# A hybrid decoder step on one core: the sample tile merged and routed first, the prompt's merge moved between the expert gathers

## The chip, the core and the metric

The kernel runs on one core of one Trainium2 chip. Its time is the device time of one execution, in microseconds (us); the smaller, the better. A core has five engines that run their own instruction streams side by side and meet at semaphores: TensorE (PE, matmuls and transposes into eight PSUM banks; its weight loads are listed as PEld), VectorE (DVE), ScalarE (ACT), GpSimd (POOL) and SyncE (SP). Sixteen DMA engines move data between HBM and the core's SBUF; SP and POOL issue the transfers here.

## The reference

One layer of a decoder for 272 prompt rows (16 meta tokens and 256 tokens) and 32 sample rows (8 sequences of 4 tokens), in float32. Both groups share the weights.

```python
h = rms_norm(xp, g_norm_mix)
qa, ka, va, qb, kb, vb, gb, ld, ga, gbr = mixer_inputs(h, pos, w_in, w_gate_up, b_gate)
ya = swa_prompt(qa, ka, va, attn_sinks)          # windowed attention, 8 heads of 64
o, s_fin = gla_chunked(qb, kb, vb, ld, s0)       # gated linear attention, 4 heads
yb = gla_output(o, gb, g_gla_norm)
m = sigmoid(ga) * (ya @ w_branch_a) + sigmoid(gbr) * (yb @ w_branch_b)
xp = xp + m @ w_out
xp = xp + peer(rms_norm(xp, g_norm_ffn), w_peer_q, peer_sub_keys, peer_u, peer_v)
...
def peer(h, w_q, sub_keys, u, v):                # 8 heads, 2 x 128 keys each
    q = (h @ w_q).reshape(T, 8, 2, 64)
    s = einsum('thcd,hcnd->thcn', q, sub_keys)
    sv, si = top_k(s, 16)                        # the best 16 of each half
    ...                                          # of 16 x 16 sums the best 16: eidx, weights wts
    act = gelu(einsum('thkd,td->thk', u[eidx], h))
    return einsum('thk,thkd->td', wts * act, v[eidx])
```

The same is done for the sample rows, with the cached keys and the cached state in place of earlier tokens. For each of the 288 rows that matter here (256 prompt rows and 32 sample rows), 8 heads pick 16 experts each: 36,864 pairs of rows `u[e]`, `v[e]` of 1024 numbers each. `u` and `v` stand side by side in one table, 8 KB a pair.

## The kernel before

The rows stand in three tiles: A and B (128 prompt rows each) and C (32 sample rows and the 16 meta rows). C comes first wherever one tile must (`ORDER`). The work is written out by hand in two parts.

**Up to the first gather.** `psum_jobs` lists the pieces that TensorE fills into the eight PSUM banks, in order, with the engine that drains each ("v" VectorE, "a" ScalarE). `open_` waits until the bank's last content is drained, `close` says that it is filled, `need` waits until a named job is drained. First come the projections of `w_in`, then attention, then the linear attention. Weights come in `UNITS` of 2 MB into the three slots of `ring`, each when the unit three places earlier has been used. `attend` turns the probabilities (`pT`), multiplies them with the values (L644, L646), and turns the result (`yaT`). `first_gate` (through `cols_of`, L539) computes one eighth of `ga` for all 288 rows.

Then comes a loop over eight blocks of 128 output columns, for all three tiles at once: the branch product `za` (L753), the second gate `gr` (L539), the branch product `zb` (L759), and in the first four blocks `us`, the sample's state update (L767); VectorE multiplies and adds (L1455 is one of these) and also builds `vblk` for `us`. Behind the loop TensorE computes the sample's part of `w_out` (`woC`, on four groups of 32 lanes, `quarters_of`, L791), the peer queries `pqC` (L791), their turned form and the key scores `psC` (L827). The prompt tiles' `w_out` (L775, 32 instructions a tile) follows `psC`, apart from half of tile A's, which stands ahead of it. Meanwhile VectorE does the routing of the sample tile (`route_step`, 14 steps: best 16 of each half, best 16 sums, expert numbers; L1532 to L1602), and TensorE spreads the outcome into lists (`spread_lists`, job `list0`, L835).

**The gathers.** There are 9 units of 32 gathers (`TILE_OF`: unit 0 is tile C, 1 to 4 are tile A, 5 to 8 tile B). A gather (POOL, `gather`, L487) fetches 128 pairs, 1.05 MB, into one of 8 buffers `uv` (`NS`), as soon as the gather 8 places earlier has been combined. For each gather q:

- TensorE spreads the rows that belong to it over the 128 lanes (`spread_rows`, L895: two matmuls of 512 columns), two gathers ahead;
- VectorE multiplies them with the `u` halves and sums (`dot`, L1653);
- ScalarE applies gelu, the weight, and places it in a 128 x 32 matrix `wz` (`weigh`, L1131 to L1138, three steps);
- TensorE adds the weighted `v` halves to the tile's sums (`combine`, L914: four matmuls of 256 columns), which frees the buffer.

The queries, scores and lists of the next units are `work` of the table `WORK`: each entry names a job, the engine that drains it, the gather behind whose `combine` TensorE runs it, and its PSUM bank. VectorE does one `route_step` behind each `dot`; the rows of tiles A and B are normed, turned and scored for unit 1 while the first gathers are on their way.

Of the kernel before, what the change touches and what calls it, by code (L numbers as in the profile page):

```python
# [41 lines left out]
NO = 288  # L42
TILES = (A, B, C)
# [62 lines left out]
def psum_jobs():  # L106


    jobs = [("gvecT", "v")]
    jobs += [(f"hT{t}.{half}", "v") for t in (A, B) for half in range(2)] + [("kv0", "a")]  # L110
    jobs += [("hT2.0", "v"), ("hT2.1", "v"), ("kv1", "a"), ("kv2", "a"), ("lrT", "v")]
    jobs += [(f"qc{j}", "a") for j in range(AG)]
    jobs += [(f"q{t}", "a") for t in TILES]
    jobs += [(f"vbT{h}", "a") for h in range(BH)] + [("ld0", "v"), ("ld1", "v")]
    jobs += [(f"kT{t}", "v") for t in TILES] + [(f"qT{t}", "a") for t in TILES]
    jobs += [(f"gb{h}", "v") for h in range(BH)] + [(f"vb{t}", "a") for t in TILES]
    jobs += [("kb0", "v"), ("kb1", "v"), ("qb0", "v"), ("qb1", "v")]
    jobs += [(f"scA.{j}", "v") for j in range(AG)]
    jobs += [("kcT0", "a"), ("kcT1", "a"), ("ga0", "a"), ("ss0", "v"), ("ss1", "v")]
    jobs += [(f"pTA.{i}", "a") for i in range(4)] + [("ga1", "a"), ("pvA", "v"), ("yaT0", "a")]  # L120
    jobs += [(f"scB.{j}", "v") for j in range(AG)]
    jobs += [("spT0", "v"), ("spT1", "v"), ("ga2", "a"), ("spv0", "v"), ("spv1", "v"), ("soT0", "v"), ("soT1", "v")]
    jobs += [(f"pTB.{i}", "a") for i in range(4)] + [("ga3", "a"), ("pvB", "v"), ("yaT1", "a")]
    jobs += [(f"keT{t}", "a") for t in TILES] + [(f"AT{t}", "v") for t in TILES]
    jobs += [(f"up{n}", "v") for n in range(5)]
    jobs += [(f"o{t}", "v") for t in TILES] + [("ga4", "a")]
    for t in TILES:
        jobs += [(f"ybT{t}", "v"), (f"ga{5 + t}", "a")]
    for m in range(KT):
        jobs += [(f"za{m}", "v"), (f"gr{m}", "a"), (f"zb{m}", "v")]  # L130
        jobs += [(f"us{m}.{x}", "v") for x in range(2) if m < BH]
    jobs += [("woC", "v"), ("kk0", "v"), ("kk1", "v"), ("sqC", "v"), (f"wo0.{A}", "v"), ("hTC", "v"), ("pqC", "a"),
             ("pqTC", "a"), ("psC", "a"), (f"wo1.{A}", "v"), (f"wo0.{B}", "v"), (f"wo1.{B}", "v"), ("list0", "v")]
    jobs += [(f"h2T{A}.{half}", "a") for half in range(2)] + [("pq1", "a"), ("ps1", "a")]
    jobs += [(f"h2T{B}.{half}", "a") for half in range(2)]
    return jobs
# [4 lines left out]
DRAINS = {"v": [n for n, e in JOBS if e == "v"], "a": [n for n, e in JOBS if e == "a"]}  # L141
ORDINAL = {n: i + 1 for e in "va" for i, n in enumerate(DRAINS[e])}
# [17 lines left out]
def prepare_at(n):  # L160

    return GROUPS // 2 * (n - 1)


WORK = [("pq2", "a", 4, 5), ("ps2", "a", 8, 6), ("list1", "v", 15, 5), ("pq3", "a", 20, 6), ("ps3", "a", 24, 5),
        ("list2", "v", 31, 7), ("fq0", "v", 36, 4)]
for _n in range(4, N_UNITS):
    WORK += [(f"pq{_n}", "a", prepare_at(_n - 1) + 6, 5), (f"ps{_n}", "a", prepare_at(_n - 1) + 10, 4),
             (f"list{_n - 1}", "v", prepare_at(_n - 1) + 15, 5)]
WORK += [("list8", "v", prepare_at(8) + 15, 4), ("fq1", "v", 5 * GROUPS + 5, 6), ("fq2", "v", NQ, 0)]  # L170
WORK_AT = {w[0]: i for i, w in enumerate(WORK)}
WORK_Q = {w[2]: w[0] for w in WORK}
WORK_DRAINS = {e: [w[0] for w in WORK if w[1] == e] for e in "va"}
WORK_ORDINAL = {n: i + 1 for e in "va" for i, n in enumerate(WORK_DRAINS[e])}


def hybrid_step(nc, x_prompt, x_sample, cache_k, cache_v, state_gla, meta_tokens, g_mix, w_in, w_gate_up, b_gate,
                sinks, g_gla, w_a, w_b, w_out, g_ffn, w_pq, sub_keys, peer_uv, g_final, cst_in,
                y_prompt, y_sample, nk_prompt, nv_prompt, ns_prompt, nk_sample, nv_sample, ns_sample):
    with ExitStack() as ctx:  # L180
# [12 lines left out]
        def sem(name):  # L193
# [27 lines left out]
        (kc,), _ = place(at, ("kc", [P, DEC_B, P]))
        (st,), at = place(at, ("st", [P, 5, 2, BV]))
        (hrow, xc), _ = place(at, ("hrow", [P, 3, D]), ("xc", [P, D]))
        (ropet, so, sm, pT), _ = place(at, ("ropet", [P, 10, 2 * ROPE]), ("so", [P, 2, P]), ("sm", [P, AH, 256]),
                                       ("pT", [P, AH, 2, P]))
        (qsz, vblk, yb, sga), _ = place(at, ("qsz", [P, BH, DEC_B, SAMP]), ("vblk", [SAMP, DEC_B, BV]),
                                        ("yb", [P, 3, 512]), ("sga", [P, 2, NT]))

# [4 lines left out]
        (hlc, hiq, loq, qpc, pqc, h2q), _ = place(mt_at + row_bytes([P, KT, NT]), ("hlc", [P, D], F32R), ("hiq", [P, 256], F32R),  # L233
                                   ("loq", [P, 256], F32R), ("qpc", [P, 2, P]), ("pqc", [P, 256]), ("h2q", [P, 256]))
        (uv0, uv1, uv2, uv3, uv4, wq1, h2, kbd), at = place(
            room_at, *((f"uv{s}", [P, 2 * D]) for s in range(5)), ("wq1", [P, KT, 512]), ("h2", [P, 2, D]),
            ("kbd", [P, PH, 2 * PK]))
        (qp, htc, sc, less, sv, si, sif, cand, cand2, fv, fpos, fij, fijf, pick, eij, rt, wsum,
         lists, idx, wT, e8, dots, acts, junk, *wz), at = place(
            at, ("qp", [P, 2, 2, P]), ("htc", [P, KT, SAMP]),  # L240
            ("sc", [P, 2, 2, 2 * PK]), ("less", [P, 2, 2, PK]), ("sv", [P, 2, 2, TOPK]), ("si", [P, 2, 2, TOPK], U32),
            ("sif", [P, 2, TOPK]), ("cand", [P, 2, TOPK * TOPK]), ("cand2", [P, 2, TOPK * TOPK]),
            ("fv", [P, 2, TOPK]), ("fpos", [P, 2, TOPK], U32), ("fij", [P, 2, TOPK], U32), ("fijf", [P, 2, TOPK]),
            ("pick", [P, 2, TOPK, TOPK]), ("eij", [P, 2, TOPK]), ("rt", [P, 4, TOPK]), ("wsum", [P, 2, 2]),
            ("lists", [P, 4, 8, TOPK]), ("idx", [P, N_UNITS, GROUPS], I32), ("wT", [P, N_UNITS, GROUPS]),
            ("e8", [P, 8, P], F32R), ("dots", [P, NS]), ("acts", [P, 2, NS]), ("junk", [P, 4, 256]),
            *((f"wz{s}", [P, 32]) for s in range(NS)))
# [21 lines left out]
        unit_landed = [sem(f"unit_landed{s}") for s in range(RING)]  # L269
        quarters_landed, keys_landed, wq1_landed, e8_landed = (sem(k) for k in ("quarters_landed", "keys_landed",  # L270
# [1480 lines left out]
```

## Time and profile before

| | |
|---|---|
| median of 3 runs | 1062.86 us (1061.52 to 1063.5) |
| the profiled execution | 1062.72 us, of which its span 1060.4 us |
| busy share of the span | PE 79%, PEld 40%, DVE 56%, ACT 34%, POOL 28% |
| TensorE's granted clock, mean | 0.82 |
| DMA | 343.24 MB in the span, mean 324 GB/s |
| of these, the gathers' queue | 306.68 MB, busy 69.2% of the span |

The span is the time from the first to the last instruction that the profile shows; the device time has 2.3 us more around it. A busy share is a mean over stages that have different limits, so it says little by itself: the slices of the span and the table by stretches, further down, show which stretch is limited by what. The granted clock is the share of TensorE's full clock, so 1.00 is 2.4 GHz and 0.5 is 1.2 GHz; a value between is a mixture of the two over the stretch.

### The profile page before, as it was taken

The numbers are of one execution on the slowest core, as the hardware profiler recorded it, in microseconds if no ns is written. First come the engines' busy times: TensorE is split into PE (matmuls) and PEld (weight loads), VectorE is DVE, ScalarE is ACT, GpSimd is POOL, SyncE is SP. The second block draws the span as 40 slices with busy tenths as digits, with TensorE's granted clock in tenths as the row PEclk, the third lists the DMA queues.
The fourth block names the chain that finished last, engine by engine and source line by source line (L and its number), as shares of the span: only waits on it lengthen the run. The fifth ranks groups of instructions, "written<-read, shape, count | busy, mean of one in ns | idle before, by whom it ended". The sixth has DMA issues, their size and how long they took to land.

```text
span 1060.4 us, 13823 instructions
## 1 busy us (share of the span) xinstructions
PE 841.2 (79%) x4660; PEld 424.4 (40%) x4660; DVE 596.0 (56%) x1472; ACT 363.5 (34%) x1140; POOL 295.4 (28%) x319
## 2 busy tenths in 40 slices
PE   5999899999886787787786787777667766787684
PEld 4677777767534342343342332222222222222221
DVE  2032234332273999999799887455544454455444
ACT  2131322200123434536644434333433333333333
POOL 3100000000105334343334333333333333333330
PEclk9999889999997988986898867667776688667865
DMA  9742211225508999999999999999999999999993
GB/s 324 232 147 80 80 34 47 80 79 170 212 1 327 386 411 417 426 426 426 426 425 427 426 426 427 425 427 428 423 427 426 426 426 427 426 428 426 425 427 117
DMA packets 70762, 343.24 MB, mean 324 GB/s; under 512 B 8947, under 2 KB 22358, under 8 KB 33814
## 3 DMA queue, kind: packets, MB, share of 16 engines
q0 software_dynamic: 42496, 306.68, 69.2%
q1 hardware_dynamic: 28198, 35.70, 10.4%
q8 instruction: 37, 0.61, 0.2%
q14 instruction: 31, 0.25, 0.1%
HBM read 339.83 MB, written 3.54 MB: 324 GB/s over the span
## 4 chain that ended last, share of the span: by engine, by line
DMA 39%; PE 21%; DVE 12%; issue 9%; ACT 3%; POOL 0%; DVEq 0%; POOLq 0%; SPq 0%; ACTq 0%
DMA uv<-in_peer_uv,idx 37%; PE ps L539 4%; DVE uv L1653 4%; PE ps L914 3%; PE ps L895 3%; PE ps L857 2%; PE ps L753 2%; PE ps L759 1%; PE ps L775 1%; DMA wq<-in_w_peer_q 1%; DVE pick L1577 1%; DVE pick L1580 1%; DVE eij L1582 1%; PE ps L767 1%; PE ps L734 1%
## 5 line engine op out<-in xcount | busy, mean ns | idle before, releaser
L1653 DVE CUSTOM_DVE_ANT_0 uv<-ps,uv 128x1024 f32<-128x1024 f32 x288 | 351.4, 1222 | 219.3 <-DMA uv<-in_peer_uv,idx 192.4
L487 POOL DMA_INDIRECT uv<-in_peer_uv,idx x288 | 274.0, 951 | 464.6 <-PE ps L914 394.2
L895 PE MATMUL ps<-hl,e 128*128 128x512 f32 x512 | 245.2, 569 | 130.6 <-DVE dots L1653 130.2
L914 PE MATMUL ps<-uv,wz 128*32 128x256 f32 x2304 | 238.8, 496 | 27.6 <-ACT wz L1138 27.1
L895 PEld LDWEIGHTS ps<-hl,e 128*128 128x128 f32 x512 | 99.2, 242 | 286.3 <-DVE dots L1653 267.7
L1131 ACT ACTIVATE acts<-dots 128x1 f32<-128x1 f32 x288 | 58.5, 203 | 403.4 <-DVE dots L1653 401.5
L539 PE MATMUL ps<-hT,ring 128*128 128x288 f32 (+2 forms) x528 | 134.6, 412 | 0.0
L914 PEld LDWEIGHTS ps<-uv,wz 128*32 128x32 f32 x2304 | 51.2, 123 | 178.9 <-ACT wz L1138 162.1
L539 PEld LDWEIGHTS ps<-hT,ring 128*128 128x128 f32 (+1 forms) x528 | 97.8, 187 | 31.5 <-issue 3.3
L1138 ACT ACTIVATE wz<-cst,acts 128x32 f32<-128x32 f32 x288 | 93.0, 323 | 9.3
L1135 ACT ACTIVATE acts<-acts,wT 128x1 f32<-128x1 f32 x288 | 85.4, 296 | 9.4
L467 POOL MEMSET kbd<- 128x2048 f32 x1 | 1.8, 1805 | 243.7 <-DVE mT L1457 243.7
L895 PE MATMUL ps<-hlc,e 128*128 128x512 f32 x64 | 27.1, 513 | 17.3 <-DVE dots L1653 16.3
L775 PE MATMUL ps<-ring,mT 128*128 128x512 f32 x64 | 28.1, 595 | 0.0
L1455 DVE TENSOR_TENSOR sga<-ps,sga 128x288 f32<-128x288 f32 x8 | 3.7, 457 | 41.5 <-PE ps L759 41.5
L1083 ACT ACTIVATE sga<-ps 128x288 f32<-128x288 f32 x8 | 3.3, 412 | 61.8 <-PE ps L539 61.8
L895 PEld LDWEIGHTS ps<-hlc,e 128*128 128x128 f32 x64 | 11.5, 220 | 32.0 <-DVE dots L1653 29.8
L1653 DVE DVE_READ_ACCUMULATOR2_ANT dots<- 128x1 f32 x288 | 24.0, 83 | 0.0
L857 PE MATMUL ps<-hT,ring 128*128 128x128 f32 x128 | 19.3, 322 | 0.8 <-ACT hT L963 0.8
L857 PEld LDWEIGHTS ps<-hT,ring 128*128 128x128 f32 x128 | 18.6, 235 | 2.8 <-issue 1.6
L775 PEld LDWEIGHTS ps<-ring,mT 128*128 128x128 f32 x64 | 11.9, 190 | 14.3 <-issue 14.3
L753 PE MATMUL ps<-yaT,ring 128*128 128x288 f32 x64 | 17.2, 412 | 0.0
(300 smaller groups left out, 743.3 us busy)
## 6 DMA issues: line engine op xcount, KB each, us to landing
ring<-in_w_in SPq DMA_DIRECT2D x6, 2048.0 KB, 10.1
ring<-in_w_in SPq DMA_DIRECT2D x5, 1024.0 KB, 5.3
uv<-in_peer_uv,idx POOLq DMA_INDIRECT x288, 15.1
ring<-in_w_out SPq DMA_DIRECT2D x2, 2048.0 KB, 8.1
ring<-in_w_branch_a SPq DMA_DIRECT2D x8, 256.0 KB, 6.3
ring<-in_w_branch_b SPq DMA_DIRECT2D x4, 512.0 KB, 6.9
ring<-in_w_peer_q SPq DMA_DIRECT2D x1, 2048.0 KB, 8.7
wq<-in_w_peer_q SPq DMA_DIRECT2D x1, 2048.0 KB, 13.5
```

The source lines that it names most:

```text
L487: pool.indirect_dma_start(uv[s][:, :], None, peer_uv, bass.IndirectOffsetOnAxis(ap=idx[:, u, at:at + 1], axis=0)).then_inc(uv_landed[s], 16)
L539: ins = pe.matmul(bank[0:n, 0:width], w[:, k, c0:c0 + n], hT[:, k, 0:width], start=(k == 0), stop=(k == KT - 1))
L734: ins = pe.matmul(bank[0:SAMP, cols], qsz[:, h, b, :], s0[:, h // 2, b, :], start=False, stop=(b == DEC_B - 1))
L753: ins = pe.matmul(bank[:, 0:NO], w[:, j, 256 + c0:256 + c0 + P], yaT[:, j, 0:NO], start=(j == 0), stop=(j == 3))
L775: ins = pe.matmul(bank, mT[:, k, COL[t]:COL[t] + P], w[:, k, :], start=(k == 0), stop=(k == KT - 1))
L857: ins = pe.matmul(bank[:, hh * P:hh * P + P], w[:, k, c0:c0 + P], hT[:, k, COL[t]:COL[t] + P], start=(k == 0), stop=(k == KT - 1))
L895: ins = pe.matmul(out, e8[:, v, :], rows[:, cols], start=True, stop=True)
L914: ins = pe.matmul(ps[32 * c:32 * c + 32, bank, c0:c0 + 256], wz[s][:, :], uv[s][:, D + 256 * c:D + 256 * c + 256], start=opens, stop=True, ...
L1131: act.activation(acts[:, 0, s:s + 1], dots[:, s:s + 1], ACT.Gelu).then_inc(gelu_done, 1)
L1135: act.activation(acts[:, 1, s:s + 1], acts[:, 0, s:s + 1], ACT.Copy, scale=wT[:, u, at:at + 1]).then_inc(factored, 1)
L1138: act.activation(wz[s][:, :], C_("slots")[:, 32 * (g % 4):32 * (g % 4) + 32], ACT.Copy, scale=acts[:, 1, s:s + 1]).then_inc(wz_ready, 1)
L1653: dve.tensor_tensor_reduce(u, rows, u, 1.0, 0.0, ALU.mult, ALU.add, dots[:, s:s + 1]).then_inc(dotted, 1)
```

## The change

The change keeps the arithmetic, except for the order in which the softmax's share is applied, and rearranges who does what when.

- **The sample tile goes alone.** Gates, branch products and merge of tile C are computed with the tile's 32 rows on four groups of 32 lanes (`cga`, `cgr`, `cza`, `czb`, merged in `mq` and turned as `mTq`); its state product `o2` uses four lane groups too. All gate groups of the prompt are 256 columns wide in place of 288 (`AB`).
- **The prompt's merge moves.** Second gates `gr0` to `gr3` stand ahead of `psC`, `gr4` to `gr7` and the branch products 0 to 2 behind it and ahead of `list0`. Branch products 3 to 7, all of `w_out` for A and B (in quarters, `wA0` to `wB3`), the turning of the normed rows (`hA`, `hB`) and `pq1`, `ps1`, `list1` become entries of `WORK`.
- **The value product is transposed.** In `attend` the values are the weights and `pT` is the moving operand (512 columns); the softmax's share is multiplied into the probabilities on VectorE before they are turned (`scaled`), and the turning of the result is gone.
- **`vblk`** is built on POOL, still in one buffer.
- **Weights** have seven slots: the three of the ring and four `tslot`s in memory of the first stage. Both halves of `w_out` are read a second time (`wo0b`, `wo1b`), and `g_norm_ffn` is loaded late.
- **The gathers** use four buffers up to gather 64 (`WIDER`), then eight.
- **Spreads are shared.** `pick_of` reorders the gathers of a unit so that neighbours need the same spread rows: one spread serves 8 gathers of tile C and 2 of the others (`SHARED`), 132 spreads in place of 288.
- Unit 1 is routed at gathers 19 to 30 and listed at 31, unit 2 from gather 38 on, each later unit 16 gathers after the one before.

```diff
-UNITS += [("ga0", "ga3"), ("ga1", "ga7")] + [(f"mix{_i}", f"zb{2 * _i + 1}") for _i in range(4)]
-UNITS += [("wo0", "wo0.1"), ("wo1", "wo1.1"), ("wq0", None)]
+UNITS = [("kv", 0, None), ("q", 1, None), ("vb", 2, None), ("gb", 0, "lrT"), ("qkb", 1, "qc3"), ("ga0", 2, "vbT3"),
+         ("ga1", 0, "gb3"), ("gr0", 1, "qb1"), ("gr1", 2, "ga3"), ("wa", 3, "pvB"), ("wb", 4, "pvB"), ("wo0", 0, "ga7"),
+         ("wo1", 5, "o2"), ("wq0", 6, "o1"), ("wq1", 0, "woC"), ("wo0b", 2, "gr7"), ("wo1b", 3, "za7")]
...
+WIDER = 64
+def slot_of(q):
+    return q % 4 if q < WIDER else q % NS
...
+for _m in range(3, KT):
+    WORK += [(f"za{_m}", "v", 2 * _m - 6, 2 * _m - 6, 5 + (2 * _m - 6) % 3),
...
-    jobs += [(f"h2T{A}.{half}", "a") for half in range(2)] + [("pq1", "a"), ("ps1", "a")]
...
@@ tensor engine, attend @@
-                for h in range(AH):
-                    c0 = 640 + (h // AG) * AD
-                    first, second = (A, C) if t == A else (A, B)
-                    n = ROWS[second]
-                    pe.matmul(bank[:, h * AD:h * AD + AD], pT[:, h, 0, :], qkv[:, first, c0:c0 + AD],
-                              start=True, stop=False)
-                    ins = pe.matmul(bank[:, h * AD:h * AD + AD], pT[0:n, h, 1, :], qkv[0:n, second, c0:c0 + AD],
-                                    start=False, stop=True)
...
+                for i, second in enumerate((A, C if t == A else B)):
+                    n = P if i == 0 else ROWS[second]
+                    for g in range(AKV):
+                        c0 = 640 + g * AD
+                        ins = pe.matmul(bank[g * AD:g * AD + AD, :], qkv[0:n, second, c0:c0 + AD],
+                                        pT[0:n, AG * g:AG * g + AG, i, :], start=(i == 0), stop=(i == 1))
...
@@ tensor engine, the loop over the gathers @@
-                if q + 2 < NQ:
-                    spread_rows(q + 2)
+                if q + 2 in SPREADS:
+                    spread_rows(SPREADS.index(q + 2))
                 combine(q)
-                if q in WORK_Q:
-                    work(WORK_Q[q])
+                for job in work_from(q):
+                    work(job)
...
@@ gpsimd @@
+            for m in range(BH):
+                if m:
+                    pool.wait_ge(filled, AT[f"us{m - 1}.1"] + 1)
+                    pool.wait_ge(vblk_ready, m)
...
+            pool.wait_ge(mixer_out, 16 * N_MIX_OUT)
+            pool.memset(kbd[:, :, :], 0.0).then_inc(zeroed, 1)
...
-                if q >= NS:
-                    pool.wait_ge(combined, q - NS + 1)
+                if BEFORE[q] is not None:
+                    pool.wait_ge(combined, BEFORE[q] + 1)
...
@@ vector engine, the loop over the gathers @@
                 dot(q)
...
+                for job in work_until("v", q):
+                    drain_work(job, q)
+                if q == 14:
+                    row_mean(1, A)
...
+                routing(q)
```

What this does to the order of instructions shows at three places. The first is TensorE from the sample's key scores to the list (names: `kbd` the keys, `qpc` the sample's queries, `mT` the merged rows, `lists` the routed lists, `tslot` the branch weights, `yaT` and `ybT` the two branches' rows). Before:

```order
L820 MATMUL ps<-cst,pqc 128x128 x2
L827 MATMUL ps<-kbd,qpc 32x256 x8
L775 MATMUL ps<-ring,mT 128x512 x24
L835 MATMUL ps<-cst,lists 128x16 x4
L845 MATMUL ps<-cst,h_121 128x128 x8
```

After:

```order
L908 MATMUL ps<-cst,pqc 128x128 x2
L620 MATMUL ps<-hT,ring 128x256 x8
L916 MATMUL ps<-kbd,qpc 32x256 x8
L620 MATMUL ps<-hT,ring 128x256 x32
L724 MATMUL ps<-yaT,tslot_143 128x256 x4
L724 MATMUL ps<-ybT,tslot_144 128x256 x4
L724 MATMUL ps<-yaT,tslot_143 128x256 x4
L724 MATMUL ps<-ybT,tslot_144 128x256 x4
L724 MATMUL ps<-yaT,tslot_143 128x256 x4
L724 MATMUL ps<-ybT,tslot_144 128x256 x4
L929 MATMUL ps<-cst,lists 128x16 x4
```

The 24 instructions of `w_out` between the scores (L827, now L916) and the list (L835, now L929) are gone; four second gates and six branch products stand there.

The second place is TensorE at the first gathers (L895, now L969, is the spread of a gather's rows, L914, now L992, the combine; `wz` are the weights, `uv` the gathered rows). Before:

```order
L895 MATMUL ps<-hlc,e_143 128x512 x6
L914 MATMUL ps<-uv_115,wz_147 32x256 x4
L895 MATMUL ps<-hlc,e_143 128x512 x2
L914 MATMUL ps<-uv_116,wz_148 32x256 x4
L895 MATMUL ps<-hlc,e_143 128x512 x2
L914 MATMUL ps<-uv_117,wz_149 32x256 x4
```

After:

```order
L969 MATMUL ps<-hlc,e_122 128x512 x2
L992 MATMUL ps<-uv_147,wz 32x256 x4
L724 MATMUL ps<-yaT,tslot_143 128x256 x4
L992 MATMUL ps<-uv_148,wz 32x256 x4
L724 MATMUL ps<-ybT,tslot_144 128x256 x4
L992 MATMUL ps<-uv_149,wz 32x256 x4
L724 MATMUL ps<-yaT,tslot_143 128x256 x4
L992 MATMUL ps<-uv_150,wz 32x256 x4
L724 MATMUL ps<-ybT,tslot_144 128x256 x4
```

A branch product (L724) now stands behind each combine of the first ten gathers, and the spreads between them are gone.

The third place is VectorE at the same gathers (L1653, now L1782, is the dot; the name in brackets is the semaphore that a row waits for; `work_filled` counts the finished entries of `WORK`). Before:

```order
L1653 ISA uv_118,dots<-ps,uv_118 128x1024 [waits uv_landed3,spread]
L1653 ISA dots 128x1
L1538 MAX sv<-less 128x8 [waits v_step] x4
L1653 ISA uv_119,dots<-ps,uv_119 128x1024 [waits uv_landed4,spread]
L1653 ISA dots 128x1
```

After:

```order
L1782 ISA uv_147,dots<-ps,uv_147 128x1024 [waits uv_landed0,spread]
L1782 ISA dots 128x1
L1632 TENSOR_TENSOR mT<-ps,mT 128x256 [waits work_filled]
L1782 ISA uv_148,dots<-ps,uv_148 128x1024 [waits uv_landed1,spread]
L1782 ISA dots 128x1
L1633 TENSOR_TENSOR sgb<-ps,sgb 128x256 [waits work_filled]
L1637 TENSOR_TENSOR mT<-mT,sgb 128x256 [waits work_drained_v]
```

Before, a step of the routing stood between two dots, and waited for VectorE's own results only; now a merge stands there that waits for TensorE's branch product of the same gather.

## Rows read from the trace of the kernel before

**Rows 1.** The page, part 2: bandwidth in 40 slices of the span.

```profile
GB/s 324 232 147 80 80 34 47 80 79 170 212 1 327 386 411 417 426 426 426 426 425 427 426 426 427 425 427 428 423 427 426 426 426 427 426 428 426 425 427 117
```

**Rows 2.** Stretches: busy us of PE, PEld, DVE, ACT, POOL; clock, DMA share, GB/s.

```profile
200.00:273.00 73.00, 72.02 (x279) 51.81 (x277) 21.12 (x37) 7.11 (x11) 0.00 (x0) 1.00 0.42 132
320.00:340.00 20.00, 12.70 (x52) 10.21 (x50) 3.63 (x10) 7.42 (x14) 10.30 (x11) 0.67 0.98 399
318.00:492.00 174.00, 130.52 (x852) 64.52 (x856) 146.97 (x430) 76.74 (x226) 70.72 (x74) 0.83 0.98 401
492.00:1046.00 554.00, 416.86 (x2388) 148.30 (x2388) 339.96 (x747) 215.10 (x733) 207.00 (x219) 0.74 1.00 422
```

**Rows 3.** The dot's line, 337:492 and 492:1061: ns, min/median/max, first and last start.

```profile
L1653 DVE CUSTOM_DVE_ANT_0 uv<-ps,uv x64: 1204/1219/1226, 338.0 to 490.6; 128x1024 f32<-128x1024 f32 x64
...
L1653 DVE CUSTOM_DVE_ANT_0 uv<-ps,uv x224: 1206/1225/1226, 492.0 to 1046.3; 128x1024 f32<-128x1024 f32 x112
```

**Rows 4.** The gather's line: ns and starts, and time to landing.

```profile
L487 POOL DMA_INDIRECT uv<-in_peer_uv,idx x288: 942/947/1618, 317.6 to 1030.9; - x144
...
DMA to landing us min/median/max: 5.7/15.1/17.6
```

**Rows 5.** The chain of waits, 200 to 320: start, us, engine, line, instructions.

```profile
201.52 1.94 PE ps L753 x8
203.46 3.88 PE ps L539 x16
...
209.28 1.91 PE ps L767 x4
...
287.17 3.69 PE ps L791 x64
...
293.41 13.95 PE ps L775 x32
...
315.46 1.05 PE ps L835 x8
```

**Rows 6.** Groups of instructions: count | busy us, mean ns | idle before, releaser.

```profile
L734 PE MATMUL ps<-s,qsz 128*32 128x128 f32 x64 | 7.7, 274 | 0.0
L646 PE MATMUL ps<-qkv,pT 48*128 48x64 f32 (+1 forms) x32 | 7.6, 323 | 0.0
L644 PE MATMUL ps<-qkv,pT 128*128 128x64 f32 x32 | 7.4, 319 | 0.0
...
L1455 DVE TENSOR_TENSOR sga<-ps,sga 128x288 f32<-128x288 f32 x8 | 3.7, 457 | 41.5 <-PE ps L759 41.5
...
L1497 DVE TENSOR_TENSOR x<-x,ps 128x512 f32<-128x512 f32 x4 | 2.7, 685 | 3.4 <-PE ps L775 3.4
```

**Rows 7.** The timeline of POOL: start, us, instruction.

```profile
284.43 0.72 POOL L494 TENSOR_TENSOR loq<-h2q,hiq 128x256 fp32r<-128x256 f32 x1
```

**Rows 8.** The timeline of DVE, first and last step of the sample's routing.

```profile
294.10 0.87 DVE L1532 MAX8 sv<-sc 128x8 f32<-128x128 f32 x4 [8.12 <-ACT sc L963]
...
314.62 0.69 DVE L1602 TENSOR_TENSOR lists<-rt,cst 128x512 f32<-128x512 f32 x1
```

**Rows 9.** The timeline around 765: idle time before, and releaser, in brackets.

```profile
763.55 1.23 DVE L1653 CUSTOM_DVE_ANT_0 uv<-ps,uv 128x1024 f32<-128x1024 f32 x1 [1.56 <-DMA uv<-in_peer_uv,idx]
...
765.75 0.64 PE L914 MATMUL ps<-uv,wz 128*32 128x256 f32 x8 [0.18 <-ACT wz L1138]
...
767.23 0.95 POOL L487 DMA_INDIRECT uv<-in_peer_uv,idx  x1 [1.85 <-PE ps L914]
...
768.79 1.08 PE L914 MATMUL ps<-uv,wz 128*32 128x256 f32 x8
```

**Rows 10.** The chain of waits over the whole span, three of its rows.

```profile
321.15 6.48 PE ps L857 x32
...
330.97 1.28 ACT L1101
...
349.03 3.77 PE ps L857 x32
```

More of the change, by code:

```diff
@@ L42 @@
 NO = 288
+AB = 256
 TILES = (A, B, C)
@@ L157 @@
 SUM_BANK = {C: 4, A: 6, B: 4}
[L160 to L170, printed above, removed]
+WIDER = 64
@@ new lines, with route_at @@
+SPREAD_OF = [sum(p <= q for p in SPREADS) - 1 for q in range(NQ)]
+def route_at(n):
+    return 19 if n == 1 else 38 + 16 * (n - 2)
+WORK = []
+for _m in range(3, KT):
+    WORK += [(f"za{_m}", "v", 2 * _m - 6, 2 * _m - 6, 5 + (2 * _m - 6) % 3),
+             (f"zb{_m}", "v", 2 * _m - 5, 2 * _m - 5, 5 + (2 * _m - 5) % 3)]
+WORK += [(f"wA{_i}", "v", 10 + _i, 10 + _i, 5 + (10 + _i) % 3) for _i in range(4)]
+WORK += [("hA0", "a", 16, 16, 7), ("hA1", "a", 16, 16, 5), ("pq1", "a", 17, 17, 6), ("ps1", "a", 19, 19, 7),
+         ("list1", "v", 31, 31, 5), ("pq2", "a", 33, 33, 5), ("ps2", "a", 35, 35, 5), ("fq0", "v", 36, 37, 4)]
@@ L221, in hybrid_step @@
[L221 to L227, printed above, removed]
+        (junk,), _ = place(at - 4096, ("junk", [P, 4, 256]))
@@ L235, in hybrid_step @@
[L235 to L247, printed above, removed]
@@ L714, in _ @@
                 close(ins)
+            bank = open_("o2")
+            need(pe, "AT2")
+            pe.wait_ge(qsz_ready, 1)
+            for h in range(BH):
+                lanes = slice(SAMP * h, SAMP * h + SAMP)
+                pe.matmul(bank[lanes, 0:BV], ats[:, h, :], vb[0:SAMP, C, h * BV:h * BV + BV], start=True, stop=False)
+            for b in range(DEC_B):
+                for h in range(BH):
+                    lanes = slice(SAMP * h, SAMP * h + SAMP)
+                    ins = pe.matmul(bank[lanes, 0:BV], qsz[:, h, b, :], s0[:, h // 2, b, :],
+                                    start=False, stop=(b == DEC_B - 1))
+            close(ins)
+            first_gate(6)
+            bank = open_("ybT2")
+            need(pe, "o2")
+            close(pe.transpose(bank[:, 0:P], ybq[:, :], ident))
+            first_gate(7)
+            quarters_of("gr", "cgr", hT[:, :, 256:NO])
+            need(pe, "soT1", "ybT2")
+            branch_quarters("wa", "cza", yaT)
+            branch_quarters("wb", "czb", ybT)
             for t in (A, B):
@@ L874, in _ @@
[L874 to L888 removed]
+            need(pe, *(DRAINS[e][-1] for e in "vax"))
@@ new lines, in _ @@
+            job = "ybT2"
+            bank = drains(job)[:, 0:P].rearrange("p (j r) -> p j r", j=BH)
+            release(dve.tensor_tensor(ybT[:, :, 256:NO], bank, gate[:, :, 256:NO], ALU.mult), job)
+            need(dve, job)
+            dve.engine_nop().then_inc(decayed, 1)
+            need(dve, "cga")
+            job = "cza"
+            bank = drains(job)
+            release(dve.tensor_tensor(mq[:, :], bank[:, 0:256], sgq[:, 0, :], ALU.mult), job)
+            job = "czb"
+            bank = drains(job)
@@ new lines, in routing @@
+            def routing(q):
+                if 19 <= q < 31:
+                    first = q - 19 + (q > 24) + (q > 29)
+                    if q == 19:
+                        work_need(dve, "ps1")
+                    for step in range(first, first + 1 + (q in (24, 29))):
+                        route_step(1, step)
+                for n in range(2, N_UNITS):
+                    if 0 <= q - route_at(n) < 14:
+                        if q == route_at(n):
+                            work_need(dve, f"ps{n}")
+                        route_step(n, q - route_at(n))
```

892 lines of the change are left out of this document (488 added, 404 removed).

## The prediction

> **What bounds the kernel now.** I read the page's slices first. The first third of the span moves 1 to 327 GB/s, the rest a flat 425 or so [rows 1]. The table by stretches says what that flat part is: from 492 to 1046 us the DMA engines are busy all the time at 422 GB/s, while VectorE and ScalarE are not full [rows 2]. It is the 288 gathers of expert rows, 1.05 MB each (128 rows of 8 KB). The line of the dot product counts them: dots 0 to 63 start between 338.0 and 490.6, dots 64 to 287 between 492.0 and 1046.3 [rows 3]. The second part costs (1046.3 - 492.0) / 223 = 2.486 us a gather, which is 1.05 MB at the rate of the wires. Behind the last dot come 1060.4 - 1046.3 = 14.1 us. So the time is "start of dot 64" + 554.3 + 14.1, that is 492.0 + 568.4 = 1060.4 us of span. The profiled execution took 1062.72 us, 2.3 more than its span, and the median of the three runs is 1062.86: I add 2.3 and take it for the median.
>
> Neither the change's spreads nor its other savings touch the 568.4: TensorE and VectorE have room there [rows 2]. I leave it as it is, and ask where dot 64 starts.
>
> **Part 1: the way to the first gather gets shorter.** Before, the first gather goes out at 317.6 [rows 4], right behind the list matmul at 315.46, which waits for the routing of the sample tile, which waits for psC, the sample's key scores, over at 293.41 [rows 5]. TensorE runs without a gap through the merge loop ahead of that, at the full clock [rows 2, 5], so its instructions add up.
> Taken off this way: sixteen branch products of 1.94 (L753 and L759): 31.0. Four of eight second gates, which go behind psC, 4 x 3.88: 15.5. Half of tile A's w_out work, 16 of the 32 instructions of 13.95: 7.0. Twelve gate groups of 256 in place of 288 columns, 12 x 3.88 / 9: 5.2 [rows 5]. The value product, 7.4 + 7.6 us before [rows 6], becomes 16 instructions of 512 columns at 13.95 / 32 = 0.44, so 7.0, or 3.5 if its two halves of 64 lanes run side by side, as the four lane groups of L791 do (64 instructions in 3.69 [rows 5]); I take 3.5, which saves 11.5. The sample's state product, 7.7 [rows 6], is also put on four lane groups: saves 0 to 5.8; I take 5.8 for the same reason. Sum: 76.0.
> Added: two quarter-wise gates (cga, cgr) like L791, 2 x 3.69, and two branch products half as long (cza, czb), 3.7: 11.1 [rows 5]. The masks vblk move to GpSimd, with one buffer, so that three of the four state updates wait for it: 0.72 us for 256 elements [rows 7] makes 2.9 for 1024, against 1.91 of matmul to hide it [rows 5]; between 0 and 8.6, I take 8. The probabilities are scaled on VectorE ahead of the transposes (1408 and 2048 elements, 1.7 and 2.4 us at the dot's 1.22 per 1024 [rows 3]), partly under cga: 0 to 8 with the sample's own norm, I take 4. Sum: 23.
> psC is over 53 us earlier. Behind it stand four gates (13.8) and six branch products (10.3), 24 us of TensorE ahead of the list; routing itself is shorter than that: 21.2 us from its first to its last instruction before [rows 8], with three of the four w_out adds and their waits in it [rows 6]. Before, the list came 22.0 after psC, so 2 are given back. First gather: 317.6 - 53 + 2 = 267; the fastest landing is 5.7 after its issue [rows 4], so dot 0 starts at about 272 in place of 338.0. I allow 10 on either side. That is a gain of 66 us at this point.
>
> **Part 2: the first 64 gathers get slower.** Here I expect all of the gain to go, and more. One turn, from the rows around 765 us [rows 9]: dot starts 763.55, its combine starts 765.75, so 2.20; combine 0.64 with TensorE at 2.4 GHz, 1.08 at 1.2 GHz; 0.84 more until GpSimd issues the next gather into this buffer. Before, up to eight buffers hide this. The change has four until gather 64.
> The heavier point is order. Gathers 0 to 9 each carry one branch product: TensorE runs it behind the combine of the same gather, and VectorE drains it between the dot of this gather and the next. So nothing overlaps: dot, three ScalarE steps, combine, branch product, merge, next dot. Queued behind that wait on VectorE is the next dot, and for it wait ScalarE, the combine, and GpSimd's next gather. Price at the upper clock: 2.20 + 0.64 + 1.72 (1.94 x 8 / 9 [rows 5]) + 0.2 of signals + 0.46 for the merge (L1455 [rows 6]) = 5.2, and 0.46 more for every second: 54.5 for ten. At the lower clock combine and product double: 76.
> Gathers 10 to 13 carry a quarter of w_out each, 16 instructions of 0.22: 2.20 + 0.64 + 3.49 + 0.66 = 7.0, or 10.9: 28 to 44 for four.
> Gathers 14 to 18, up to the first routing step: square, root with two table loads of 1.28 [rows 10], norm, eight transposes, pq1 (3.77, or 6.48 at the lower clock [rows 10]), ps1, and ScalarE's copies of each, in one row with six dots of 1.31: 22 to 27.
> Gathers 19 to 30: twelve dots of 1.31 and fourteen routing steps of together 17.6 (the 21.2 of [rows 8] less three adds and their waits): 32 to 36, VectorE alone.
> Gather 31: its list comes only behind its own combine, and gather 32 needs that list. The queue runs dry: 2.20 + 0.64 + 1.05 (list [rows 5]) + 0.3 + 0.84 + 5.7 = 10.7; 10.5 to 12.
> Dot 0 to dot 32: 147 with the upper clock throughout, 195 with the lower; the middle is 171. Before, half of 152.6 [rows 3].
> Dots 32 to 64 by the same prices: 32 to 36 with pq2 and ps2 held by ScalarE's copies 18 to 20; 37 to 40, tile B's four quarters as above with three routing steps and a root between, 34.5 to 51; 41 to 52, twelve dots, eleven routing steps, the norm, 35.5 to 39; 53 to 63, eleven dots, ten steps, the subtraction of the low halves, 28 to 31. Sum 116 to 141, middle 128.
> The 4 MB of w_out that are read a second time, and g_ffn, fall into this half-empty stretch and cost nothing; in a full one they would cost 4.7 MB / 426 GB/s = 11 us. The shared spreads save TensorE 156 pairs of matmuls, nearly all where it waits anyway: nothing.
>
> **Which clock.** In the table by stretches TensorE's granted clock is 1.00 in the merge loop, 0.83 in the first gathers, 0.74 later and 0.67 at 320 to 340, where it waits for others between pieces [rows 2]: about half of the time at either level where it is used in pieces. In the new stretch it has 2.4 us of work in 5.2, so I take the middle. The Trainium skill ("TensorE: Matmul & The Clock Gate", part 1) states it as a rule: the gated, slow state is the default, and only activity lifts it. The row at 320 to 340 agrees. By that rule the new stretch would be at 1.2 GHz throughout, and the sums 195 and 141: this is the third rival below.
>
> **The sum.** Dot 64: 272 + 171 + 128 = 571. Span: 571 + 568.4 = 1139.4. Time: 1142 us, 7.4% slower.
>
> **Rivals.**
> A. Upper clock throughout: 272 + 147 + 116 + 568.4 + 2.3 = 1106.
> B. Lower clock throughout: 272 + 195 + 141 + 568.4 + 2.3 = 1179.
> C, the one on the other side: four buffers keep the wires full. A buffer's turn is 1.31 + 0.89 + 1.08 + 0.84 = 4.1, with 5.7 to land 9.8 us for four gathers, 2.46 each, just the pace of the wires. Then dot 64 is at 272 + 64 x 2.46 + 8 (the dry queue at gather 32) = 437, and the time 1008. For it: before, the first 64 dots went at 2.42 each with routing between them [rows 3]. Against it: the wait for a product that stands behind the same gather's combine. It decides at (492 - 272) / 64 = 3.44 us a gather: below that the kernel gets faster. The Trainium skill ("DMA: Bandwidth & Descriptors", Anatomy of one DMA) gives 2.0 us and bytes / 436 GB/s, an estimate of 4.4 us for 1.05 MB; by it four buffers would have room, 8.5 us for four gathers. The shortest landing here is 5.7, so this trace leaves them none.
> D. The change does not bring the first gather forward, because something else holds psC: GpSimd clears kbd only when the sample state is written out, and the weights of both halves must have landed in their slots. With dot 0 at 338.0 again: 1142 + 66 = 1208.
>
> **Chances.** The forecast 0.48, A 0.18, B 0.17, C 0.07, D 0.05, and 0.05 for an end between A and C. The range takes in A and B with the front's 10 us: 1096 to 1180. Within 0.2% of before, about what a measurement of this kernel tells apart, would be chance: 0.02. Faster 0.08, slower 0.90.
>
> **What would show it.** Right: first gather at 257 to 277; 64 dots that take about 300 us in place of 154, at some 225 GB/s; VectorE idle ahead of the merges with the branch product as the releaser; a gap of over 10 us at dot 32; 2.48 us a gather from dot 64 on. Wrong: a slice of the first 64 gathers at over 400 GB/s (C), a first gather after 290 (D), or a pace after dot 64 other than 2.46 to 2.50, which would mean that the 568.4 does not carry over.

## The result and the profile after

The changed kernel takes 1132.18 us (median of 4 runs, 1127.84 to 1136.44) against 1062.19 us: a ratio of 1.066, with a 95% interval of 1.0639 to 1.0681. The forecast was 1142, with a range of 1096 to 1180. The profiled execution took 1127.84 us, the shortest of the four and 1.8 more than its span of 1126.0; the steps below are compared with this span.

The page of the changed kernel, part 2, bandwidth and granted clock in 40 slices of 28.15 us each; the first gather goes out in the tenth:

```profile
PEclk9999999797679656985657667675565555555555
GB/s 313 249 81 150 1 225 271 90 75 224 150 242 150 236 287 228 228 243 322 340 419 427 427 426 426 426 426 426 427 423 427 427 427 426 427 427 426 425 428 145
```

The slices 10 to 20 move 150 to 340 GB/s, where the kernel before had 386 to 428 from its slice 14 on, but for the last [rows 1]. From slice 21 on the two are alike. The dot's line of the changed kernel, gathers 0 to 63 and 64 to 287, as [rows 3]:

```profile
L1782 DVE CUSTOM_DVE_ANT_0 uv<-ps,uv x64: 1202/1222/1226, 263.1 to 551.0; 128x1024 f32<-128x1024 f32 x64
...
L1782 DVE CUSTOM_DVE_ANT_0 uv<-ps,uv x224: 1202/1225/1226, 553.4 to 1112.2; 128x1024 f32<-128x1024 f32 x112
```

Dot 0 starts 75 us earlier than before (263.1 against 338.0), dot 64 starts 61 us later (553.4 against 492.0). So the first 64 gathers take 290.3 us in place of 154.0: 75 us were gained ahead of them, and 136 are lost in them. The table by stretches of the changed kernel (columns as in [rows 2]) tells where:

```profile
core 0: us, PE busy (x) PEld busy (x) DVE busy (x) ACT busy (x) POOL busy (x), PEclk, DMA share, GB/s
...
263.10:333.00 69.90, 42.54 (x162) 25.76 (x162) 17.79 (x36) 8.19 (x30) 9.47 (x10) 0.70 0.57 202
333.00:362.30 29.30, 19.25 (x98) 13.75 (x98) 6.34 (x13) 3.27 (x12) 3.79 (x4) 0.94 0.54 186
...
380.40:421.10 40.70, 16.66 (x108) 4.68 (x112) 30.31 (x95) 13.22 (x40) 9.47 (x10) 0.53 0.77 288
421.10:432.90 11.80, 4.85 (x26) 2.44 (x22) 1.58 (x6) 0.82 (x3) 3.79 (x4) 0.50 0.34 114
...
447.60:482.70 35.10, 22.81 (x124) 16.08 (x124) 9.91 (x35) 7.67 (x22) 6.63 (x7) 0.95 0.58 210
...
553.40:1112.20 558.80, 379.81 (x2227) 130.02 (x2230) 362.21 (x846) 220.20 (x740) 209.95 (x221) 0.59 1.00 419
```

In the first row, gathers 0 to 9, no engine is full: VectorE is busy 17.8 of 69.9 us, the DMA engines 57%. Such a row means a chain, in which each engine waits for the next. The timeline of one turn (start, us, engine, instruction; in brackets the idle time before and what ended it) is that chain:

```profile
270.49 1.22 DVE L1782 CUSTOM_DVE_ANT_0 uv<-ps,uv 128x1024 f32<-128x1024 f32 x1
...
272.68 0.64 PE L992 MATMUL ps<-uv,wz 128*32 128x256 f32 x8 [2.57 <-ACT wz L1248]
273.25 3.30 PE L724 MATMUL ps<-ybT,tslot 128*128 128x256 f32 x8
274.16 0.95 POOL L574 DMA_INDIRECT uv<-in_peer_uv,idx  x1 [5.98 <-PE ps L992]
276.59 0.42 DVE L1633 TENSOR_TENSOR sgb<-ps,sgb 128x256 f32<-128x256 f32 x1 [4.88 <-PE ps L724]
277.05 0.42 DVE L1637 TENSOR_TENSOR mT<-mT,sgb 128x256 f32<-128x256 f32 x1
277.39 1.22 DVE L1782 CUSTOM_DVE_ANT_0 uv<-ps,uv 128x1024 f32<-128x1024 f32 x1
```

Dot, combine, branch product, merge, next dot: 6.9 us, and VectorE sits idle 4.88 of them, with the branch product L724 as the releaser. The data of the next gather are not what it waits for: over gathers 0 to 9 VectorE waits 51.9 us for products (27.0 and 24.9, ten times), and for gathered rows only once, 3.0 us ahead of dot 0.

### The profile page after: what moved, and what is told of

Same layout as the page of the kernel before. It is cut to its first block, busy times and chain, and to the rows that moved or that the text cites. A ratio compares the mean times of both kernels' runs of the same rounds, so it can differ in the third digit from the quotient of the medians.

```text
span 1126.0 us, 13626 instructions
## 1 busy us (share of the span) xinstructions
PE 784.5 (70%) x4547; PEld 397.5 (35%) x4547; DVE 593.7 (53%) x1476; ACT 369.1 (33%) x1143; POOL 303.2 (27%) x322
## 3 DMA queue, kind: packets, MB, share of 16 engines
q1 hardware_dynamic: 25126, 40.42, 10.8%
## 4 chain that ended last, share of the span: by engine, by line
DMA 38%; PE 23%; DVE 9%; issue 8%; ACT 7%; POOL 1%; DVEq 0%; POOLq 0%; ACTq 0%
DMA uv<-in_peer_uv,idx 38%; PE ps L992 6%; DVE uv L1782 5%; PE ps L724 4%; PE ps L620 3%; PE ps L1004 3%; PE ps L942 2%; ACT wz L1248 2%; ACT acts L1245 2%; ACT acts L1241 1%; PE ps L880 1%; PE ps L705 1%; PE ps L929 1%; ACT h L1273 1%; POOL vblk L537 1%
## 5 line engine op out<-in xcount | busy, mean ns | idle before, releaser
L992 PE MATMUL ps<-uv,wz 128*32 128x256 f32 x2304 | 283.8, 582 | 304.2 <-ACT wz L1248 303.8
L1782 DVE CUSTOM_DVE_ANT_0 uv<-ps,uv 128x1024 f32<-128x1024 f32 x288 | 351.2, 1222 | 218.8 <-DMA uv<-in_peer_uv,idx 213.0
L992 PEld LDWEIGHTS ps<-uv,wz 128*32 128x32 f32 x2304 | 55.4, 133 | 500.2 <-ACT wz L1248 484.9
L620 PE MATMUL ps<-hT,ring 128*128 128x256 f32 (+3 forms) x528 | 128.6, 402 | 0.0
L969 PE MATMUL ps<-hlb,e 128*128 128x512 f32 x128 | 75.9, 693 | 0.0
L969 PE MATMUL ps<-hla,e 128*128 128x512 f32 x128 | 66.7, 615 | 0.0
L969 PEld LDWEIGHTS ps<-hlb,e 128*128 128x128 f32 x128 | 31.3, 304 | 49.5 <-issue 48.7
L969 PEld LDWEIGHTS ps<-hla,e 128*128 128x128 f32 x128 | 27.6, 266 | 40.2 <-issue 30.3
L1782 DVE DVE_READ_ACCUMULATOR2_ANT dots<- 128x1 f32 x288 | 23.9, 83 | 0.0
L724 PE MATMUL ps<-yaT,tslot 128*128 128x256 f32 x64 | 23.8, 537 | 0.0
L724 PE MATMUL ps<-ybT,tslot 128*128 128x256 f32 x64 | 22.6, 517 | 0.0
L942 PEld LDWEIGHTS ps<-hT,tslot 128*128 128x128 f32 x128 | 19.0, 239 | 2.8 <-issue 2.8
L942 PE MATMUL ps<-hT,tslot 128*128 128x128 f32 x128 | 19.8, 327 | 0.0
```

The lines of the kernel that those rows point to most:

```text
L620: ins = pe.matmul(bank[0:n, 0:width], w[:, k, c0:c0 + n], hT[:, k, 0:width], start=(k == 0), stop=(k == KT - 1))
L724: ins = pe.matmul(out, w[:, j, mt * P:mt * P + P], rows[:, j, 0:AB], start=(j == 0), stop=(j == 3))
L942: ins = pe.matmul(bank[:, hh * P:hh * P + P], w[:, k, c0:c0 + P], hT[:, k, COL[t]:COL[t] + P], start=(k == 0), stop=(k == KT - 1))
L969: ins = pe.matmul(ps[:, 2 * (k % 2) + n, :], e8[:, v, :], rows[:, cols], start=True, stop=True)
L992: ins = pe.matmul(ps[32 * c:32 * c + 32, bank, c0:c0 + 256], wz[q % NS], uv[s][:, D + 256 * c:D + 256 * c + 256], start=opens, stop=True, ...
L1782: dve.tensor_tensor_reduce(u, rows, u, 1.0, 0.0, ALU.mult, ALU.add, dots[:, s:s + 1]).then_inc(dotted, 1)
```

## The experiments

**Later drains.** VectorE takes a product behind the next dot, so that TensorE computes it while that dot runs (of a row's numbers, the first is the gather behind whose combine TensorE runs the job, the second the gather behind whose dot VectorE drains it):

```diff
-    WORK += [(f"za{_m}", "v", 2 * _m - 6, 2 * _m - 6, 5 + (2 * _m - 6) % 3),
-             (f"zb{_m}", "v", 2 * _m - 5, 2 * _m - 5, 5 + (2 * _m - 5) % 3)]
+    WORK += [(f"za{_m}", "v", 2 * _m - 6, 2 * _m - 5, 5 + (2 * _m - 6) % 3),
+             (f"zb{_m}", "v", 2 * _m - 5, 2 * _m - 4, 5 + (2 * _m - 5) % 3)]
...   (wA and wB likewise)
```

> Edit: of the changed kernel, VectorE takes each branch product and each quarter of w_out behind the dot of the next gather and not of the same one. Theory S (the row dot, combine, product, merge, next dot is what makes the first gathers slow): gathers 0 to 13 take 40 to 64 us in place of 99, gathers 37 to 40 12 to 20 in place of 35; the time falls by 45 to 75, to 1057 to 1087. Rival F (four buffers are too few, whatever the order): the gathers only wait for their data instead, less than 15 us are gained, the time stays above 1115.

Measured: 1072.32 us (1069.75 to 1076.39), 59.9 less. Gathers 0 to 13 take 53.6 us in place of 99.2, gathers 37 to 40 18.2 in place of 35.1. The stretch of gathers 0 to 12 in this kernel's table:

```profile
263.10:304.30 41.20, 36.89 (x218) 23.90 (x218) 22.13 (x43) 10.64 (x39) 11.32 (x12) 0.92 0.99 386
```

Not one instruction was taken away. TensorE is now busy 36.9 of 41.2 us, the DMA engines 99%, and the granted clock is 0.92 in place of 0.70 to 0.94, which shortens the products themselves: the timeline of this kernel has

```profile
276.21 2.00 PE L724 MATMUL ps<-ybT,tslot 128*128 128x256 f32 x8
```

where the turn above has 3.30. So the gain of 45.6 us at gathers 0 to 13 has two parts, the overlap and the faster products, which this run doesn't separate; ten products 1.3 shorter would be 13 us, an estimate from these two rows. Theory S holds, rival F falls. A new wait shows at gather 13, in the same timeline:

```profile
310.88 5.43 PE L1004 MATMUL ps<-tslot,mT 128*128 128x256 f32 x16 [6.37 <-DMA tslot<-in_w_out]
```

This is the second read of `w_out`, of which the prediction said that it costs nothing in a half-empty stretch. The stretch is no longer half empty, and the read comes late (18.8 us from issue to landing, against 11.2 in the changed kernel).

**Four buffers alone.** The kernel before, with the changed kernel's four buffers up to gather 64:

```diff
+def slot_of(q):
+    return q % 4 if q < WIDER else q % NS
...
-                if q >= NS:
-                    pool.wait_ge(combined, q - NS + 1)
+                if BEFORE[q] is not None:
+                    pool.wait_ge(combined, BEFORE[q] + 1)
```

> Edit: the kernel before, with four buffers up to gather 64 and eight from there, as in the changed kernel; nothing else. Theory S: four buffers alone cost something, since a gather lands 5.3 us or more after its issue and its buffer is held 4 us longer: 2.5 to 3.1 us a gather in place of 2.42, so 5 to 45 us, time 1067 to 1107. Rival F: four buffers are the main cause, dots 0 to 64 take 260 us or more, time over 1165. A third possibility, rival C of the prediction: the wires stay full with four, time 1062.

Measured: 1112.05 us (1110.26 to 1113.89), a ratio of 1.0475 (1.0458 to 1.0493), 49.9 more than before. Its dots 0 to 63, and its table for the same stretch:

```profile
L1663 DVE CUSTOM_DVE_ANT_0 uv<-ps,uv x64: 1203/1225/1225, 338.6 to 535.2; 128x1024 f32<-128x1024 f32 x64
```

```profile
338.60:538.20 199.60, 146.63 (x815) 65.43 (x814) 147.20 (x426) 70.00 (x217) 62.34 (x65) 0.69 0.88 324
```

64 gathers take 199.6 us, 3.12 each, at 324 GB/s, where eight buffers gave 401 [rows 2]. The time is 5 us over the upper end of theory S and far from F, and it closes the prediction's rival C: in this kernel four buffers do not keep the wires full. The estimate of 4.4 us for a landing, by the Trainium skill ("DMA: Bandwidth & Descriptors", Anatomy of one DMA), on which room for four rested, is under the shortest landing of the changed kernel too, 5.3 us.

**Eight buffers from gather 44.** `WIDER = 44` in place of 64 in the changed kernel.

> Edit: of the changed kernel, eight buffers from gather 44 on in place of 64 (the memory is free then). If four buffers cost time where routing stands between the dots: dots 44 to 64 take 50 to 54 us in place of 61, and the stretch from dot 64 to the last dot 554 in place of 559: 8 to 16 us less, 1116 to 1124. If they don't: within 4 us of the changed kernel, 1128 to 1136.

Measured: 1116.07 us (1112.88 to 1116.72), 16.1 less. In this kernel dots 44 to 64 take 50.5 us (493.3 to 543.8) in place of 61.3 (492.2 to 553.4), and from dot 64 to the last dot pass 553.4 us (543.8 to 1097.2) in place of 558.8. Both parts came as expected: 10.8 and 5.4. The second part belongs to a term of the prediction, the 568.4 behind dot 64. A kernel that reaches gather 64 with only four gathers on their way has fewer in store there, which fits it but isn't shown apart from it. Its size varies: over the runs below and above the same 224 gathers take 556.3 to 559.7 us where four buffers last up to gather 64, and 553.2 to 555.1 with eight from gather 44 on.

**Each gather its own spread.** `SHARED = [1] * NQ`, with the second spread issued ahead of the loop.

> Edit: of the changed kernel, each gather has its own spread again (288 in place of 132); the order of the gathers stays. Theory N (the prediction's): TensorE has room for it, the time stays within 5 us. Rival K: the additional work lifts TensorE's granted clock, which was 0.70 at gathers 0 to 9 and 0.59 behind dot 64; then combines and products there run at 2.4 GHz more often, the ten turns take 55 to 62 us in place of 70, and the time falls by 8 to 20. A second rival: the spread stands ahead of the combine and delays it, 0.4 us a gather in the first 64, the time rises by 10 to 25.

Measured: 1129.89 us (1125.17 to 1133.11), the same within the runs' scatter. The table of this kernel for gathers 0 to 9 and behind gather 64:

```profile
264.10:331.80 67.70, 47.26 (x180) 27.00 (x180) 17.75 (x35) 8.18 (x30) 9.43 (x10) 0.76 0.57 205
...
552.90:1109.00 556.10, 411.94 (x2428) 150.26 (x2426) 362.01 (x845) 220.26 (x740) 210.50 (x221) 0.78 1.00 421
```

The clock does rise, from 0.70 to 0.76 and, behind gather 64, from 0.59 to 0.78; a combine instruction there has a median of 404 ns in place of 634. The time does not follow: behind gather 64 the wires set the pace, and the ten turns take 67.7 us, where rival K would have needed 55 to 62. Nor do the added spreads delay the first 64 gathers, as the second rival had it (288.8 us in place of 290.3). So sharing the spreads takes 624 instructions away (13,626 in place of 14,250), lets TensorE's clock fall, and is worth nothing either way.

**Both.** The later drains and eight buffers from gather 44.

> Edit: of the changed kernel, both the later drains (by one gather) and eight buffers from gather 44 on. If the two causes are separate, their gains add up: 1132 - 60 - 16 = 1056, within 4. If the later drains already took what the wider queue gives (both only fill the wires), the gain of the second shrinks to under 6: 1066 or more.

Measured: 1055.39 us over 10 runs (1053.95 to 1064.58), ratio to before 0.9958 (0.9936 to 0.9979). The gains add up (1056 was expected): the two causes are separate.

**The read and the list earlier.** On top of that, the products that use `w_branch_a` go first, and `list1` one gather earlier:

```diff
+    WORK += [(f"za{_m}", "v", _m - 3, _m - 2, 5 + (_m - 3) % 3),
+             (f"zb{_m}", "v", _m + 2, _m + 3, 5 + (_m + 2) % 3)]
...
-         ("list1", "v", 31, 31, 5)
+         ("list1", "v", 30, 31, 5)
```

> Edit: e5, and in it the five branch products of side a go at gathers 0 to 4 and those of side b at 5 to 9, so that the slot of w_branch_a comes free at gather 4 and not 8 and the second read of w_out is issued some 15 us earlier; and list1 stands behind the combine of gather 30, not 31. Expected: the wait of 6.4 us for that read at gather 13 goes, and the gap between dots 31 and 32 falls from 11.7 to 7 or 8: together 8 to 12 us, time 1044 to 1048. Rival: the wires are full there by then, so the read and the gathers only change places: 3 to 5 us, for the list alone.

Measured: 1048.52 us (1047.18 to 1050.55), 6.9 less than with both alone. By the traces gathers 10 to 13 take 16.8 us in place of 24.5, and the wait for the read falls from 6.32 to 1.41:

```profile
305.95 3.69 PE L1004 MATMUL ps<-tslot,mT 128*128 128x256 f32 x16 [1.41 <-DMA tslot<-in_w_out]
```

The gap from dot 31 to dot 32 is 9.5 in place of 11.7 (7 to 8 was expected). So the gain lies between the expectation and its rival. Gathers 14 to 30 take 3.4 more (63.4 in place of 60.0), but 60.5 in the last kernel below, which has the same order there; whether the gathers behind the read pay for part of its gain stays open.

**Gates between the state updates.** In the changed kernel, second gates 0 to 2 fill the time in which GpSimd builds the next mask:

```diff
             sample_update(0)
+            second_gate(0)
             sample_update(1)
...
+            second_gate(1)
             sample_update(2)
+            second_gate(2)
             sample_update(3)
```

> Edit: of the changed kernel, the second gates 0, 1 and 2 stand between the four state updates of the sample, and not behind them, so that GpSimd builds the next mask while TensorE works. Expected: the updates take 1.9 us each again (2.4 GHz), the three waits of 1.9 go, the first gather goes out 8 to 11 us earlier, at 246 to 249, and the whole time falls by as much, to 1121 to 1124. Rival: the chain of the sample tile (norm, turn, queries) is late by then instead: under 4 us.

Measured: the first gather goes out at 249.5 in place of 257.3, 7.8 earlier. The time is 1128.27 us (1122.47 to 1132.73), 3.9 less, where 8 to 11 were expected, and inside the scatter of both kernels; between the kernel before this paragraph and the one behind it, the same edit shows 8.5. The updates take 1.92 us each again, and this kernel's chain of waits (start, us, what) tells why the first gather gains 7.8 and not the 11.1 by which the changed kernel's updates are longer than before (shown further down):

```profile
208.15 1.92 PE ps L879 x4
...
211.24 6.00 DMA out<-s
...
217.29 1.81 POOL kbd L547
...
222.14 1.07 PE ps L915 x16
```

The key scores (L915) now wait for VectorE to fill `kbd`, VectorE for GpSimd to clear it (L547), and GpSimd until the sample state has been written out. This is the place that rival D of the prediction named; it did not hold anything in the changed kernel, and costs TensorE 3.3 us of idle time once the rest is faster (7.8 + 3.3 = 11.1).

**All of them.**

> Edit: e6 and the gates between the updates together. Expected, if the gains add up: 1132 - 60 - 16 - 10 - 10 = 1036, 1030 to 1043, 2.5% under the kernel before. If the earlier start only meets a later wait (the weights for the gathers' products, the routing of unit 1), it keeps the time of e6.

Measured: 1040.0 us (1037.95 to 1041.98, 5 rounds), ratio to the kernel before 0.9795 (0.9779 to 0.9812), 8.5 less than without the gates. Dot 0 starts at 255.5, dot 64 at 467.8. This version beats both kernels, with all that the change set out to do, later drains, eight buffers from gather 44 on, and the two reorderings above.

## Why the prediction was right, step by step

| step | predicted | measured in the profile |
|---|---|---|
| dot 0 starts | 272 (10 either way) | 263.1 |
| gathers 0 to 9 | 54.5 to 76, middle 65 | 69.9 |
| 10 to 13 | 28 to 44, middle 36 | 29.3 |
| 14 to 18 | 22 to 27 | 18.1 |
| 19 to 30 | 32 to 36 | 40.7 |
| 31 | 10.5 to 12 | 11.7 |
| 32 to 36 | 18 to 20 | 14.7 |
| 37 to 40 | 34.5 to 51 | 35.1 |
| 41 to 52 | 35.5 to 39 | 36.1 |
| 53 to 63 | 28 to 31 | 34.6 |
| dot 64 to the end | 568.4 | 572.6 |
| span | 1139.4 | 1126.0 |

The mechanism held: the first gather comes earlier, the chain over a product in the same gather eats that and more, the queue runs dry at gather 32, and the wires set the pace from gather 64 on. The first experiment shows it, since it changes nothing but the place of the drains and gives 59.9 us back. What the prediction called the lighter point, four buffers, weighs nearly as much: 49.9 us in the kernel before. The later drains bring gathers 0 to 63 from 290.3 us to 234.1, where the kernel before takes 154.0.

Five terms were mis-sized, by up to 9 us a step and in both directions. That the forecast came within 10 us of the median is in part luck.

**The front, 9 us too late.** `psC` ends at 231.0, 62.4 us earlier, not 53, and the first gather goes out at 257.3, at the edge of the 257 to 277 that were allowed. One error is `cga`, charged with 3.69 us on TensorE's path. Before, TensorE waited there for the softmax; the timelines of before and of the changed kernel at the first transpose of the probabilities:

```profile
118.78 0.47 PE L633 MATMUL ps<-cst,sm 128*128 128x128 f32 x1 [3.27 <-ACT soft L1022]
```

```profile
119.28 0.33 PE L749 MATMUL ps<-cst,sm 128*128 128x128 f32 x1 [1.75 <-DVE sm L1450]
```

The wait for the scaled probabilities still ends only 0.5 us later, with 3.66 us of `cga` ahead of it: the added work fell into a gap that I had not looked for.

A second error stands behind the merge loop. There the sum takes TensorE's instructions only, but the chain of before held a transfer, of weights for the peer queries:

```profile
273.56 13.47 DMA wq<-in_w_peer_q
```

Between the loop and the end of `psC` TensorE was idle 4.2 us, 2.0 of them for this transfer; in the changed kernel it isn't idle from the last update to the end of `psC`. The rest of the 9 us is not broken down.

The value product gave 11.2 us where 11.5 were taken, but by luck. Its first and last instructions before, and all of them in the changed kernel, are:

```profile
125.98 0.33 PE L644 MATMUL ps<-qkv,pT 128*128 128x64 f32 x2
...
133.10 0.69 PE L646 MATMUL ps<-qkv,pT 48*128 48x64 f32 x2
...
154.93 0.33 PE L644 MATMUL ps<-qkv,pT 128*128 128x64 f32 x2
...
158.22 0.39 PE L646 MATMUL ps<-qkv,pT 128*128 128x64 f32 x2
```

```profile
124.63 2.08 PE L760 MATMUL ps<-pT,qkv 128*64 128x512 f32 x8
...
147.55 1.94 PE L760 MATMUL ps<-pT,qkv 128*64 128x512 f32 x8
```

The two rows of 7.4 and 7.6 overlap, so that they are 7.8 + 3.7 = 11.5 us and not 15.0; 7.5 were saved there. The other 3.7 came from the turning of the result with the waits ahead of it, which is gone and had no term in the sum.

Of the 74.9 us by which dot 0 comes earlier, 60.3 are the first gather's. The other 14.6 lie behind it: before, the norm, queries and scores for unit 1 stood between the first gather and the first spread, and dot 0 came 20.3 us after that gather; now it is 5.8. The prediction has this gain in its 5.7 for a landing, without naming where it comes from.

The masks went the other way. The chain of the changed kernel:

```profile
190.77 1.92 PE ps L880 x4
...
192.76 1.90 POOL vblk L537
...
194.70 3.26 PE ps L880 x4
...
198.03 1.89 POOL vblk L537
...
199.97 3.79 PE ps L880 x4
```

The four updates take 18.8 us (190.8 to 209.6) where they took 4 x 1.91 before: 11.1 added, above my bound of 8.6. GpSimd was faster than estimated (1.9 us, not 2.9), but the updates themselves doubled, from 1.92 to 3.79, because TensorE's clock fell while it waited (0.62 from 190.8 to 209.6). I had priced the wait and not what it does to the work behind it.

**The clock of the pieces.** I took the middle between the two levels everywhere. Gathers 0 to 9 came nearer to the price at the lower clock, 76 (combine 0.64, product 3.30), gathers 10 to 13 and 37 to 40 to that at the upper clock, 28 and 34.5 (16 instructions of `w_out` in 3.67 but for the first; clock 0.94 and 0.95). The Trainium skill ("TensorE: Matmul & The Clock Gate", part 1) has the throttled state as the default, which activity releases. As I read it in rival B, it would have put the whole stretch at 1.2 GHz; with the clock at 0.50 to 0.95 from piece to piece the trace doesn't bear this out as a whole. It does between dots 31 and 32, where TensorE is busy 4.85 of 11.8 us at 0.50.

**Stretches that are full of routing** (19 to 30, 53 to 63) took 5 to 7 us more than the middle of what VectorE's work adds up to. That sum left out that each gather of four buffers may land late: over the first 64 gathers VectorE waits 37.4 us for gathered rows, in 25 of them. The second experiment prices this in the kernel before, the third for gathers 44 to 63.

**The small stretches** (14 to 18, 32 to 36) were summed as one row of steps, of which some run side by side (at gathers 14 to 18 VectorE, ScalarE and TensorE are busy 10.0, 9.2 and 8.7 of 18.1 us): 4 to 6 us too much each.

**Behind gather 64**, 572.6 in place of 568.4. The pace is 2.51 us a gather, outside the 2.46 to 2.50 beyond which, by the prediction, the 568.4 does not carry over. With eight buffers from gather 44 on it does: 553.4 to the last dot, in place of 558.8 (554.3 before).

## What to carry to other kernels

Work that is put "between" the steps of a pipeline joins the chain when its result is taken in the step in which it is asked for. Taken a step later, it can run beside the step; here this one column in a table of due times was worth 60 us. Before moving work into a stretch that hides it, ask what else hides there: with half the buffers gone, the stretch had nothing left to hide a wait in, and once it was full again, a read that had been free came late.

## What the runs showed of the hardware that was not expected

- Short waits can double the work behind them. State updates of 1.92 us took 3.26 to 3.79 behind waits of 1.9 us for the masks, and 1.9 again with gates in place of the waits. Eight instructions of the branch product take 1.73 us in a block (48 in 10.36), 2.00 in the kernel with later drains, and 3.0 to 3.7 us in the chain, mostly right behind a combine at the upper level (0.64).
- A busier TensorE can be a faster one: 14,250 instead of 13,626 instructions in the profile with each gather's own spread, a combine instruction of 404 instead of 634 ns, and the same time.
- Behind gather 64 a TensorE at 1.2 GHz for most of the time (0.59) kept the gathers at 419 GB/s; with 0.74 before it was 422 [rows 2].
